# Summing all gathered rows of the second expert table on VectorE

### Which function is being tuned?

```python
def chunk(args):
    xc, ic, gc = args      # 128 tokens, their 8 x 16 row numbers, their gates
    a = jax.nn.gelu(jnp.einsum('td,thkd->thk', xc, jnp.take(u_tab, ic, axis=0), preferred_element_type=F32))
    return jnp.einsum('thk,thkd->td', (gc * a).astype(v_tab.dtype), jnp.take(v_tab, ic, axis=0))
```

### What does the change do?

All eight rows of a round are multiply-adds on VectorE. The diagonals, their matmuls, the opening and closing matmuls of the two banks, and VectorE's adds from these banks are gone. A slot is free again once VectorE has used its row.

```diff
--- before.py
+++ after.py
@@ -52,9 +52,6 @@
 HK = HEADS * TOPK
 RING = 8
 ROUNDS = HK // RING
-PE_ROWS = (0, 2, 4, 6)
-DVE_ROWS = (1, 3, 5, 7)
-DIAGS = len(PE_ROWS)
 TWO_PI_HI = 6.28125
 TWO_PI_LO = 2 * math.pi - 6.28125
 MAGIC = 12582912.0
@@ -1533,25 +1530,19 @@
 
 
         slot_in = [sem(f"expert_row_in{j}") for j in range(RING)]
-        u_used, v_used, diag_ready = sem("u_rows_used"), sem("v_rows_used"), sem("diagonals_ready")
+        u_used = sem("u_rows_used")
         staged, w_staged, granted = sem("indices_staged"), sem("weights_staged"), sem("slots_granted")
         acc_used, w_granted = sem("v_rows_added"), sem("weights_space_granted")
-        dots_kept, sum_done, sum_read = count("dots_kept"), count("expert_sum_done"), count("expert_sum_read")
+        dots_kept = count("dots_kept")
         ring = view("RING", 0, RING * D).rearrange("p (j d) -> p j d", j=RING)
         expert = view("PEER", 0, 640).bitcast(U32).rearrange("p (t n) -> p t n", t=NT)
         gate = view("PEER", 640, 640).rearrange("p (t n) -> p t n", t=NT)
         dots = view("PEER", 1280, 128)
         w_all = view("PEER", 1408, 128)
-        diag = view("PEER", 1536, DIAGS * P).rearrange("p (s n) -> p s n", s=DIAGS)
         aslot = view("PEER", 2176, 2 * RING)
         islot = view("PEER", 2208, 2 * RING).bitcast(U32).rearrange("p (s n) -> p s n", s=2)
         wslot = view("PEER", 2240, 2 * RING).rearrange("p (s n) -> p s n", s=2)
         peer_rounds, peer_tiles, tiles_summed = [0], [0], [0]
-
-        @block.tensor
-        def _(pe):
-
-            pe.sem_inc(v_used, DIAGS)
 
         def top16(dve, lists):
 
@@ -1742,10 +1733,7 @@
 
         def v_free(pool, j, r):
 
-            if j in PE_ROWS:
-                pool.wait_ge(v_used, r * len(PE_ROWS) + (DIAGS + PE_ROWS.index(j) + 1))
-            else:
-                pool.wait_ge(acc_used, r * len(DVE_ROWS) + (DVE_ROWS.index(j) + 1))
+            pool.wait_ge(acc_used, r * RING + (j + 1))
 
         def gather_rounds(table, t, first, first_round, later, later_round, ready):
 
@@ -1782,7 +1770,7 @@
 
         tables = [I["peer_u"].rearrange("l e d -> (l e) d"), I["peer_v"].rearrange("l e d -> (l e) d")]
         PAIR = 2 * RING
-        NP, ND = len(PE_ROWS), len(DVE_ROWS)
+        ND = RING
 
         def experts(l, t, beside, u_every, v_every):
 
@@ -1864,47 +1852,23 @@
                 nc.scalar.copy(wslot[:, parity], w_all[:, bass.ds(r * RING, RING)]).then_inc(w_staged, 1)
                 act.wait_ge(w_staged, r + (ROUNDS * k + 1))
 
-            def v_round(act, pe, dve, r, parity, rows):
-
-                if act is not None:
-                    if rows[0] == 0:
-                        stage_weights(act, r, parity)
-                    for j in rows:
-                        if j in PE_ROWS:
-                            q = PE_ROWS.index(j)
-                            act.wait_ge(v_used, r * NP + (NP * ROUNDS * k + q + 1))
-                            nc.scalar.activation(diag[:, q % DIAGS], ident, ACT.Copy, scale=wslot[:, parity, j:j + 1]).then_inc(diag_ready, 1)
-                if pe is not None:
-                    for j in rows:
-                        if j in PE_ROWS:
-                            q = PE_ROWS.index(j)
-                            pe.wait_ge(slot_in[j], r * 16 + (16 * s_v + 16))
-                            pe.wait_ge(diag_ready, r * NP + (NP * ROUNDS * k + q + 1))
-                            nc.tensor.matmul(ps[:, BANKS], diag[:, q % DIAGS], ring[:, j, 0:512], start=False, stop=False)
-                            nc.tensor.matmul(ps[:, BANKS + 1], diag[:, q % DIAGS], ring[:, j, 512:1024], start=False, stop=False).then_inc(v_used, 1)
+            def v_round(act, dve, r, parity, rows):
+
+                if act is not None and rows[0] == 0:
+                    stage_weights(act, r, parity)
                 if dve is not None:
                     for j in rows:
-                        if j in DVE_ROWS:
-                            q = DVE_ROWS.index(j)
-                            dve.wait_ge(slot_in[j], r * 16 + (16 * s_v + 16))
-                            if q == 0:
-                                dve.wait_ge(w_staged, r + (ROUNDS * k + 1))
-                            if not isinstance(r, int) or ND * (ROUNDS * k + r) + q:
-
-                                dve.wait_ge(acc_used, r * ND + (ND * ROUNDS * k + q))
-                            nc.vector.scalar_tensor_tensor(acc, ring[:, j, :], wslot[:, parity, j:j + 1], acc, ALU.mult, ALU.add).then_inc(acc_used, 1)
+                        dve.wait_ge(slot_in[j], r * 16 + (16 * s_v + 16))
+                        if j == 0:
+                            dve.wait_ge(w_staged, r + (ROUNDS * k + 1))
+                        if not isinstance(r, int) or ND * (ROUNDS * k + r) + j:
+
+                            dve.wait_ge(acc_used, r * ND + (ND * ROUNDS * k + j))
+                        nc.vector.scalar_tensor_tensor(acc, ring[:, j, :], wslot[:, parity, j:j + 1], acc, ALU.mult, ALU.add).then_inc(acc_used, 1)
 
             @block.scalar
             def _(act):
                 act.wait_ge(*weighted)
-            zeros = zero_w[:, 0:1].to_broadcast([P, 512])
-
-            @block.tensor
-            def _(pe):
-                if k:
-                    pe.wait_ge(*sum_read.now())
-                for b in range(2):
-                    nc.tensor.matmul(ps[:, BANKS + b], zero_w, zeros, start=True, stop=False)
             n, step = 0, RING
             while n < HK and not done:
                 if n % RING == 0:
@@ -1913,56 +1877,38 @@
 
                 @block.scalar
                 def _(act):
-                    v_round(act, None, None, n // RING, n // RING % 2, rows)
+                    v_round(act, None, n // RING, n // RING % 2, rows)
 
                 piece()
 
-                @block.tensor
-                def _(pe):
-                    v_round(None, pe, None, n // RING, n // RING % 2, rows)
-
-                @block.vector
-                def _(dve):
-                    v_round(None, None, dve, n // RING, n // RING % 2, rows)
+                @block.vector
+                def _(dve):
+                    v_round(None, dve, n // RING, n // RING % 2, rows)
                 n += step
             if n < HK:
                 full_pair = -(-n // PAIR)
 
-                def rest(act, pe, dve, eng):
+                def rest(act, dve, eng):
                     for m in range(n, full_pair * PAIR, step):
-                        v_round(act, pe, dve, m // RING, m // RING % 2, range(m % RING, m % RING + step))
+                        v_round(act, dve, m // RING, m // RING % 2, range(m % RING, m % RING + step))
                     if full_pair * PAIR < HK:
                         with eng.Fori(full_pair, HK // PAIR) as i:
                             for parity in range(2):
-                                v_round(act, pe, dve, i * 2 + parity, parity, range(RING))
+                                v_round(act, dve, i * 2 + parity, parity, range(RING))
 
                 @block.scalar
                 def _(act):
-                    rest(act, None, None, act)
-
-                @block.tensor
-                def _(pe):
-                    rest(None, pe, None, pe)
-
-                @block.vector
-                def _(dve):
-                    rest(None, None, dve, dve)
-
-            @block.tensor
-            def _(pe):
-                for b in range(2):
-                    nc.tensor.matmul(ps[:, BANKS + b], zero_w, zeros, start=False, stop=True).then_inc(*sum_done.up())
-            in_banks = sum_done.now()
+                    rest(act, None, act)
+
+                @block.vector
+                def _(dve):
+                    rest(None, dve, dve)
+
             piece()
 
             @block.vector
             def _(dve):
-                dve.wait_ge(*in_banks)
                 dve.wait_ge(acc_used, ND * ROUNDS * (k + 1))
-                for half in range(2):
-                    cols = slice(half * 512, (half + 1) * 512)
-                    nc.vector.tensor_tensor(acc[:, cols], ps[:, BANKS + half], acc[:, cols], ALU.add).then_inc(*sum_read.up())
-                dve.wait_ge(*sum_read.now())
                 link(dve, dve_did, nc.vector.tensor_tensor(acc, acc, gates[:, min(t, 1)], ALU.mult))
                 link(dve, dve_did, nc.vector.tensor_tensor(x[:, t], x[:, t], acc, ALU.add))
             tiles_summed[0] += 1
```

### Where does the old version spend its time?

One profiled execution on the slowest core, in us unless ns is written; L12 is line 12 of the kernel. 1 busy time (PEld: TensorE's weight loads), 2 busy tenths in 40 slices (PEclk: granted clock), 3 DMA queues, 4 the chain that ended last, 5 costly groups with the idle time before them and its releaser, 6 DMA issues.

```text
span 5960.5 us, 37467 instructions
## 1 busy us (share of the span) xinstructions
PE 2762.7 (46%) x7984; PEld 1261.7 (21%) x7999; DVE 3514.5 (59%) x6779; ACT 655.5 (11%) x1644; POOL 3165.8 (53%) x2884
## 2 busy tenths in 40 slices
PE   7755545578503572470264164588305306216126
PEld 1343223233201111140022022343102102002002
DVE  6023565762499744558645746833677777775664
ACT  1111111230001000110010011211001001001001
POOL 0000315550177654556775776742277777777776
PEclk9767668798757886795696597698658759659569
DMA  5243546782188896898897898865389899999899
GB/s 207 81 122 111 206 96 250 249 271 76 61 300 289 281 338 231 301 333 272 315 340 287 301 341 302 311 232 210 129 307 330 302 322 327 312 324 329 305 324 333
DMA packets 462311, 1543.67 MB, mean 259 GB/s; under 512 B 48604, under 2 KB 62044, under 8 KB 457772
## 3 DMA queue, kind: packets, MB, share of 16 engines
q0 software_dynamic: 368640, 1342.34, 64.1%
q1 hardware_dynamic: 93512, 199.50, 9.9%
HBM read 1529.38 MB, written 12.29 MB: 259 GB/s over the span
## 4 chain that ended last, share of the span: by engine, by line
PE 25%; DMA 23%; DVE 20%; issue 15%; POOL 14%; ACT 1%; POOLq 1%; SPq 1%; DVEq 1%; ACTq 0%
POOL arena L1764 13%; DMA arena<-in_peer_v_dram,arena 9%; DVE arena L1806 6%; DMA arena<-in_peer_u_dram,arena 6%; PE ps L1610 4%; PE ps L1883 3%; PE ps L1884 3%; DMA arena<-in_ada_w_dram 3%; PE ps L661 3%; PE ps L771 2%; DVE arena L1895 2%; PE ps L313 2%; DMA arena<-in_odd_w_in_dram 2%; PE ps L810 2%; DMA arena<-in_peer_w_q_dram 1%
## 5 line engine op out<-in xcount | busy, mean ns | idle before, releaser
L1764 POOL DMA_INDIRECT arena<-in_peer_u_dram,arena x1280 | 1590.6, 1243 | 929.7 <-DVE arena L1806 438.6
L1764 POOL DMA_INDIRECT arena<-in_peer_v_dram,arena x1280 | 1401.9, 1095 | 849.4 <-PE ps L1884 301.6
L1806 DVE CUSTOM_DVE_ANT_0 arena<-arena 128x1024 f32<-128x1024 f32 x1280 | 1546.8, 1225 | 471.5 <-DMA arena<-in_peer_u_dram,arena 429.6
L1883 PE MATMUL ps<-arena 128*128 128x512 f32 x1280 | 750.4, 670 | 2076.8 <-ACT arena L1876 1591.1
L1895 DVE SCALAR_TENSOR_TENSOR arena<-arena 128x1024 f32<-128x1024 f32 x640 | 822.7, 1285 | 801.4 <-DMA arena<-in_peer_v_dram,arena 612.6
L1883 PEld LDWEIGHTS ps<-arena 128*128 128x128 f32 x1280 | 210.4, 200 | 2517.9 <-issue 1275.3
L1757 POOL COPY arena<-arena 128x8 uint32 (+1 forms) x320 | 173.3, 541 | 998.6 <-DVE arena L1730 997.3
L1884 PE MATMUL ps<-arena 128*128 128x512 f32 x1280 | 692.9, 624 | 0.0
L1876 ACT ACTIVATE arena<-arena 128x128 f32<-128x128 f32 x640 | 249.4, 401 | 1147.8 <-PE ps L1884 1145.8
L1884 PEld LDWEIGHTS ps<-arena 128*128 128x128 f32 x1280 | 257.4, 201 | 333.9 <-issue 333.9
L1610 PE MATMUL ps<-arena 128*128 128x128 f32 (+1 forms) x1024 | 291.6, 444 | 55.8 <-DMA arena<-in_peer_w_q_dram 55.8
(11 more groups left out here) (230 smaller groups left out, 2610.5 us busy)
## 6 DMA issues: line engine op xcount, KB each, us to landing
arena<-in_ada_w_dram SPq DMA_DIRECT2D x24, 2048.0 KB, 11.1
arena<-in_peer_w_q_dram SPq DMA_DIRECT2D x16, 2048.0 KB, 13.6
arena<-in_peer_u_dram,arena POOLq DMA_INDIRECT x1280, 6.0
arena<-in_peer_v_dram,arena POOLq DMA_INDIRECT x1280, 6.0
arena<-in_even_w_in_dram SPq DMA_DIRECT2D x8, 2048.0 KB, 13.7
arena<-mod_rows SPq DMA_DIRECT2D x8, 1536.0 KB, 6.6
arena<-in_odd_w_in_dram SPq DMA_DIRECT2D x6, 2048.0 KB, 19.3
arena<-s_in SPq DMA_DIRECT2D x4, 2048.0 KB, 10.3
```

What stands on the lines that cost most here:

```text
L1764: nc.gpsimd.indirect_dma_start(out=ring[:, j, :], out_offset=None, in_=table, in_offset=bass.IndirectOffsetOnAxis(ap=islot[:, parity, j:j ...
L1806: nc.vector.tensor_tensor_reduce(ring[:, j, :], ring[:, j, :], h[:, t, :], 1.0, 0.0, ALU.mult, ALU.add, kept).then_inc(u_used, 1)
L1883: nc.tensor.matmul(ps[:, BANKS], diag[:, q % DIAGS], ring[:, j, 0:512], start=False, stop=False)
```

### How fast was the old version?

| what | value |
|---|---|
| time, median of 3 runs (5943.08 to 5972.43) | 5953.69 us |
| span of the profiled execution | 5960.5 us |
| VectorE busy | 3514.5 us (59%) |
| TensorE matmul busy | 2762.7 us (46%) |
| GpSimd busy | 3165.8 us (53%) |
| ScalarE busy | 655.5 us (11%) |
| HBM read, mean rate | 1529.38 MB, 259 GB/s |
| multiply-adds of the second table on VectorE | 640, 822.7 us |
| matmuls of the second table | 2 x 1280, 750.4 + 692.9 us |
| diagonal builds on ScalarE | 640, 249.4 us |

### What did the forecast say?

Transfers were taken to bound stages alone with gathers, VectorE those beside routing or mixer work, TensorE some others. Terms +20 +100 +30 +10 -75 -20 -20 gave +45 us, or 5999; predicted 6000 us, range 5910 to 6090.

### Faster or slower?

Slower: a run takes 5.1% more time than it did.

The changed kernel took 6259.41 us (median of 4 runs, 6235.34 to 6308.6) against 5963.06 us for the kernel before in the same comparison (4 runs): ratio 1.0507, interval 1.0466 to 1.0548. It is 296 us slower. The profiled execution has a span of 6252.1 us against 5960.5.

What follows compares the result with a forecast made beforehand.

Steps and rivals of the forecast that it cites:

- Beside routing: Three second-table stages of the second layer's sample: VectorE needs about 152 + 91 us of 210, 33 us more each, +100.
- The first sample pass of layer 0: Its second-table stage, beside routing: VectorE goes from 199 to 290 us, +30 us.
- Stages alone with gathers: Three second-table stages, said to be bound by transfers with VectorE still fitting: 5 to 10 us lost each, 20 together.
- The stage of the first prompt pass: Second-table stage beside mixer work: TensorE has 204 us, but VectorE rises from 163 to 254 of 260, only -20 us.
- The stage of the second prompt pass: Second-table stage where TensorE sets the pace: 89 us of expert matmuls vanish from the chain and VectorE fits, -75 us.
- The second sample pass of layer 0: Its second-table stage was said to have slack and was given +10 us.
- The closing sums: Sums ending each of ten tiles: they no longer read PSUM, about -20 us together.

### Why was the prediction wrong?

The prediction gave 6000 us, range 5910 to 6090; the kernel took 6259.41 us against 5963.06, outside the range. The direction held; its size was far too small.

The main cause of the slowdown is the 640 multiply-adds of 1.285 us that VectorE took over. With the multiply-adds of the even rows left out, and TensorE still free of them, the kernel took 5936.27 us, 323 us less than the changed one. They cost through VectorE's own time, in the stages where it also has routing or mixer work, and through GpSimd, whose gathers wait at their start for a VectorE instruction that reads two tensors from SBUF. In the three stages that have nothing but gathers beside them, this second way is nearly the whole loss: of 78 us, 74 are longer gather instructions. With the running sum moved to PSUM and everything else as in the changed kernel it took 6149.33 us, 110 less; that takes away the waits that the kernel before had as well.

By step (a stage is the second-table part of one tile's pass, measured from its first to its last gather):

- Beside routing (the three routed tiles of the second layer's sample), the prediction added VectorE's busy time, 152 + 91 us in a stage of 210, for 33 us more each, 100 together. It measured 114 (203 to 243, 204 to 243, 202 to 238 us). This step was right. With only two more rows of eight on VectorE, two of these stages took 212 and 211 us: its idle time takes up the first rows, and what exceeds it costs. The third took 218 and does not show this.
- The first sample pass of layer 0, also beside routing, was given +30 and lost 53 (250 to 304 us). The method was right, the size too small.
- Stages alone with gathers were said to be "bound by transfers" and to lose 20 us together. This step failed: they lost 78 (195 to 222, 196 to 227, 193 to 213). With the sum in PSUM they took 176, 179 and 175 us, the DMA engines moving 382 GB/s in one of them against 343 in that of the kernel before; so the transfers had not been the bound. GpSimd's issue was, nearly alone before (9 to 14 us of such a stage were waits for a slot) and alone after (2 us or less): gather instruction plus the time to the next, 1054 + 477 ns in one stage of the kernel before and 1261 + 479 ns after. A gather that started in a multiply-add ended 0.811 us after that one's end. The prediction reckoned with some 1.65 us a row for VectorE to fit into; from the first to the last gather the stage gave 1.53.
- The stage of the first prompt pass was priced at -20, because TensorE lost work and VectorE's sum just fitted. This was the costliest failure: +53 us (252 to 305). With the multiply-adds of the even rows left out the stage took 264, at nearly the same clock, so the added rows cost 41 of the 53. VectorE's rows stand between pieces of the mixer that run in turn on TensorE, ScalarE and VectorE, so that fitting by busy time is not enough: the chain of waits had 30.9% of the stage, 94 us, in the multiply-adds. TensorE's clock fell too, from 0.93 to 0.51, and the mixer's largest group of matmuls grew on the chain from 35 to 64 us; the prediction put nothing for it. With matmuls of constants in the place of the expert ones the clock was 0.81, that group 37 us, and the stage still 318: the clock has a part, but not the loss.
- The stage of the second prompt pass was priced at -75 and gave 31 (367 to 336 us). With half of the rows left out it took 312, so the added rows cost 24 of it. The other 20 us were missing without them too, at a granted clock of 0.74 against 0.91; whether the clock made them no run shows. Over its neighbourhood the chain of waits now has 16.4% in the multiply-adds, where before it had 20.3% in the expert matmuls.
- The second sample pass of layer 0 was priced at +10 and measured 12 (258 to 269).
- The closing sums were priced at -20. The two adds from PSUM had taken 0.69 us each, 14 us over ten passes, and from the last multiply-add of a pass to the first dot product of the next it was 1 to 3 us shorter in seven of nine cases and 12 and 14 in two. But all that lies outside the second-table stages became 13 us longer together, so this term does not show in the time.

Of the some 213 us that the stages' terms missed, 72 lie in the first prompt pass, 58 in the stages alone, 44 in the second prompt pass, and 39 in the others.

### What carries over to other kernels?

Where GpSimd issues gathers one after another, add instruction and gap before calling the stage bound by transfers, and look at where the gather starts beside VectorE: an instruction with two SBUF operands holds it up, and the same one with its accumulator in PSUM does not. Work moved to an engine fits a stage by busy time only if that stage's chain is not made of short pieces that run through several engines in turn. And matmuls that are taken away may take TensorE's clock with them: in the first prompt stage those of the expert rows had been 72 us of the chain of waits, and without them and with as many multiply-adds as before the stage was 264 us long against 252, at about half the clock. How much of that is the clock, no run isolates.

### What did the runs show of the hardware?

- A gather that started while VectorE ran an instruction with two inputs from SBUF, with over 0.2 us of it left, ended 0.811 us after that instruction's end (98% of 968 that started in a multiply-add of the changed kernel, within 25 ns). 67 gathers of the kernel before that started up to 0.13 us ahead of a multiply-add took 0.937 us in the median, as undisturbed ones do, and so did those that started in its first 0.1 us (0.93 to 0.96 us, but for one of 32).
- A multiply-add over 128 x 1024 in f32 took 1285 ns with its sum in SBUF and 1288 ns with it in two PSUM banks; eleven of them took 15.26 us, 1.39 us each.
- Gathers of 4 KB rows reached 382 GB/s over a stage of 176 us, with the DMA engines at 0.99.
- The granted clock of the first prompt stage was 0.93 with the expert matmuls and 0.51 without them, though 420 matmuls of the mixer remained in it. The Trainium skill, "TensorE: Matmul & The Clock Gate", section "What's actually happening", gives the two rates as 1.2 and 2.4 GHz. The trace agrees: eight matmul records of one mixer group took 4.58 us at the low clock and 2.36 to 2.37 in the kernel before.
